# Dilated attention in a hybrid decoder layer: four PSUM banks for the projections, partial sums loaded one turn ahead, and half of the gated rows loaded behind the attention

## The edit

- Projection tiles go round four banks: tile t lies in bank t % 4 and waits for the freeing of tile t - 4. ScalarE and VectorE read the same banks (six places where % 3 becomes % 4, two of them shown).
- The two loads of partial sums of a block leave SP in the turn after its projection, at the end of that turn, instead of two turns after it and ahead of the load for z. Their waits go with them.
- The transposing load of rows for z is issued in every second turn of dilation 1, for blocks 0 to 7; the loads of blocks 8 to 15 follow at the end of the attention's program on SP. Four semaphores, one for each token group, take the place of one, and `dve_z` waits at the first "g" tile of each token group for its four loads.

```diff
@@ SIGNALS
-    "u_st0", "u_st1", "u_in", "g_zero", ...
+    "u_st0", "u_st1", "u_in0", "u_in1", "u_in2", "u_in3", "g_zero", ...
@@ sp_attention
+    def other_groups(J):
+
+        if J == 0:
+            for k in range(3):
+                sp.wait_ge(s["st_out%d" % k], 16 * len(range(k, 32, 3)))
+        if J >= 3:
+            sp.wait_ge(s["pv"], 4 * (32 + J - 3) + 4)
+        for nat, dd in ((m.nat4, 4), (m.nat16, 16)):
+            sp.dma_start(out=nat[J % 3].rearrange("p b e -> p (b e)"),
+                         in_=m.scr[dd][J * 128:(J + 1) * 128, :]).then_inc(s["nat_in%d" % (J % 3)], 16)
+
+    def gated_rows(J):
+        sp.dma_start_transpose(out=m.ubT[:, J], in_=m.scru[J * 128:(J + 1) * 128, :]).then_inc(s["u_in%d" % (J // 4)], 16)
+
     for i, a, b, c, e in iterations():
         if e is not None:
             out_columns(e)
         if 1 <= i <= NB:
             key_columns(ALLB[i - 1])
-        if b is not None and b.d == 1 and not b.halo:
-            if b.J == 0:
-                for k in range(3):
-                    sp.wait_ge(s["st_out%d" % k], 16 * len(range(k, 32, 3)))
-            if b.J >= 3:
-                sp.wait_ge(s["pv"], 4 * (32 + b.J - 3) + 4)
-            for nat, dd in ((m.nat4, 4), (m.nat16, 16)):
-                sp.dma_start(out=nat[b.J % 3].rearrange("p b e -> p (b e)"),
-                             in_=m.scr[dd][b.J * 128:(b.J + 1) * 128, :]).then_inc(s["nat_in%d" % (b.J % 3)], 16)
         if a is not None and a.d == 1 and not a.halo:
             if a.J == 0:
                 sp.wait_ge(s["k_mm"], last.n + 1)
                 sp.wait_ge(s["v_mm"], last.n + 1)
                 sp.wait_ge(s["u_st0"], 128)
                 sp.wait_ge(s["u_st1"], 128)
-            sp.dma_start_transpose(out=m.ubT[:, a.J], in_=m.scru[a.J * 128:(a.J + 1) * 128, :]).then_inc(s["u_in"], 16)
+            if a.J % 2 == 0:
+                gated_rows(a.J // 2)
         if c is not None and c.d != 1:
...
+        if 1 <= i <= NB and ALLB[i - 1].d == 1 and not ALLB[i - 1].halo:
+            other_groups(ALLB[i - 1].J)
+    for J in range(8, NT):
+        gated_rows(J)
@@ attn_project
-    if tile >= 3:
-        who, count = FREED_BY[tile - 3]
+    if tile >= 4:
+        who, count = FREED_BY[tile - 4]
         pe.wait_ge(s[who], count)
     for c in range(8):
-        mm = pe.matmul(m.banks[tile % 3], lhsT=m.hsrc(b.L0, 128, b.d, c), rhs=W[:, c, :], start=(c == 0), stop=(c == 7))
+        mm = pe.matmul(m.banks[tile % 4], lhsT=m.hsrc(b.L0, 128, b.d, c), rhs=W[:, c, :], start=(c == 0), stop=(c == 7))
...
@@ dve_z
     v.wait_ge(s["ua_in0"], 128)
     v.wait_ge(s["ua_in1"], 128)
-    v.wait_ge(s["u_in"], 256)
     for k, (tg, which, fc) in enumerate(Z_TILES):
+        if which == "g" and fc == 0:
+            v.wait_ge(s["u_in%d" % tg], 64)
         v.wait_ge(s["sz"], k + 1)
```

More of the change, by code:

```diff
@@ L347 @@
     "st_out0", "st_out1", "st_out2", "nat_in0", "nat_in1", "nat_in2",
-    "u_st0", "u_st1", "u_in", "g_zero", "w2part", "negb", "wglr", "glr_ps", "glr", "glrd", "glrb", "glrc", "lgt_ps", "ef",
+    "u_st0", "u_st1", "u_in0", "u_in1", "u_in2", "u_in3", "g_zero", "w2part", "negb", "wglr", "glr_ps", "glr", "glrd", "glrb", "glrc", "lgt_ps", "ef",
     "sp", "cum", "nr", "ek", "eq", "dec", "k_ps", "q_ps", "ktT", "qtT", "kt_ps", "ktk", "kd_in0", "kd_in1", "kd_in2", "kd_in3", "gt_ps", "gt", "s_ps", "u0", "sb0",
@@ L975, in act_turns @@
                 act.wait_ge(s["ssq"], a.n + a.m - 1)
-            act.activation(out=m.sqs[(a.n + a.m) % 2], in_=m.banks[a.kt % 3], func=AF.Square, scale=0.125).then_inc(
+            act.activation(out=m.sqs[(a.n + a.m) % 2], in_=m.banks[a.kt % 4], func=AF.Square, scale=0.125).then_inc(
                 s["sqk"], 1)
@@ L984, in act_turns @@
                 act.wait_ge(s["pv"], 4 * OWN_THROUGH[a.n - 6])
-            act.activation(out=m.V[a.n % 7][:, :, 0:64], in_=m.banks[a.vt % 3].rearrange("p (h e) -> p h e", e=64),
+            act.activation(out=m.V[a.n % 7][:, :, 0:64], in_=m.banks[a.vt % 4].rearrange("p (h e) -> p h e", e=64),
                            func=AF.Copy).then_inc(s["v_free"], 1)
@@ L994, in act_turns @@
             act.wait_ge(s["ssq"], a.n + a.m)
-            act.activation(out=m.sqs[(a.n + a.m + 1) % 2], in_=m.banks[a.qt % 3], func=AF.Square, scale=0.125).then_inc(
+            act.activation(out=m.sqs[(a.n + a.m + 1) % 2], in_=m.banks[a.qt % 4], func=AF.Square, scale=0.125).then_inc(
                 s["sqq"], 1)
@@ L1272, in norm_tile @@
     def norm_tile(n_tile, tile, n, w, done):
-        bank = m.banks[tile % 3].rearrange("p (h e) -> p h e", e=64)
+        bank = m.banks[tile % 4].rearrange("p (h e) -> p h e", e=64)
         x = n_tile % 2
```

## What the kernel has to compute

```python
h = rmsnorm(x) * g
qA, kA, vA, zA, qB, kB, vB, aB, zB, gA, gB = split(h @ W_in)
# A: for each group, keys and queries are normalised per head, partly rotated,
#    and every query sees 129 keys of its residue class (dilation d)
o_g, max_g, den_g = strided_window_attention(q_g, k_g, v_g)
w_g = den_g * exp(max_g - max over groups)
attn = sum_g(w_g * o_g) / sum_g(w_g)
y_a  = (attn * silu(zA)) @ W_projA
y_b  = (headnorm(gla(qB, kB, vB, aB)) * silu(zB)) @ W_projB
x = x + (sigmoid(gA) * y_a + sigmoid(gB) * y_b) @ W_out
x = x + (p @ W_ple) * sigmoid(rmsnorm(x) * g_ple @ W_ple_gate)
```

## Baseline

| | us |
|---|---|
| median of 3 runs | 1239.74 (1238.27 to 1239.79) |
| the profiled execution | 1239.93 |
| its span, on core 7, the slowest | 1238.4 |
| spans of the eight cores | 1223.1 to 1238.4 |
| PE busy in the span | 1107.5 (89%) |
| DVE, ACT, POOL busy | 694.0, 589.2, 78.6 |

### Its profile

The page is one execution under the profiler, slowest core; times in us unless marked ns, Lnnn a source line. Parts: engine busy times, 40 slices in busy tenths (PEclk is TensorE's granted clock), DMA queues, the critical chain, the costliest instruction groups (busy, mean ns, idle before and its releaser), DMA issues.

```text
span 1238.4 us, 22747 instructions; the slowest of 8 cores (1223.1 to 1238.4 us)
## 1 busy us (share of the span) xinstructions
PE 1107.5 (89%) x6604; PEld 555.9 (45%) x6604; DVE 694.0 (56%) x1351; ACT 589.2 (48%) x1371; POOL 78.6 (6%) x121
## 2 busy tenths in 40 slices
PE   2676998888778999989999889959999999999998
PEld 1333554444445566544544344424444444444443
DVE  3889536566855566565555655624433333337765
ACT  2677537767744555555666545533331211124422
POOL 1000001000010000000000000030001211000011
PEclk9899999999999999999999999989999999999999
DMA  8665205511055412345325888690035585009733
GB/s 202 152 153 154 77 13 80 88 39 40 28 88 84 65 41 51 53 74 98 75 53 74 133 133 123 113 146 5 1 102 65 69 102 68 1 7 212 163 128 121
DMA packets 184904, 107.63 MB, mean 87 GB/s; under 512 B 147664, under 2 KB 172496, under 8 KB 184784
## 3 DMA queue, kind: packets, MB, share of 16 engines
q1 hardware_dynamic: 131312, 63.67, 24.9%
q0 software_dynamic: 53472, 42.51, 21.3%
HBM read 91.30 MB, written 16.84 MB: 87 GB/s over the span
## 4 chain that ended last, share of the span: by engine, by line
PE 59%; DVE 13%; DMA 9%; ACT 8%; issue 8%; SPq 1%; DVEq 1%; ACTq 1%; POOL 0%; POOLq 0%
PE bank L501 14%; PE bank L881 9%; PE bank L841 7%; DMA kqT<-kqn 4%; PE bank L917 4%; PE bank L898 4%; PE bank L876 4%; DMA nat<-scr 3%; PE bank L689 2%; PE bank L874 2%; PE bank L653 2%; PE bank L525 2%; ACT ubb L1098 2%; DMA Wgl<-w_in 1%; DVE kqn L1283 1%
## 5 line engine op out<-in xcount | busy, mean ns | idle before, releaser
L501 PE MATMUL bank<-wbuf,hTo 128*128 128x512 bf16 x1152 | 269.0, 382 | 9.6 <-DVE kqn L1283 9.3
L501 PEld LDWEIGHTS bank<-wbuf,hTo 128*128 128x128 bf16 x1152 | 127.8, 119 | 112.5 <-issue 19.2
L1006 ACT ACTIVATE PT<-bank 128x512 bf16<-128x512 f32 x192 | 104.3, 596 | 57.8 <-PE bank L527 57.4
L881 PE MATMUL bank<-hTo,wfc 128*128 128x512 bf16 x512 | 120.9, 379 | 0.0
L1168 ACT ACTIVATE sg<-bank 128x512 f32<-128x512 f32 x64 | 38.2, 597 | 152.0 <-PE bank L881 152.0
L1269 DVE TENSOR_REDUCE ssq<-sqs 128x8 f32<-128x512 f32 x117 | 79.8, 682 | 44.1 <-ACT sqs L995 41.0
L501 PE MATMUL bank<-wbuf,hTh 128*128 128x512 bf16 x336 | 80.9, 384 | 9.0 <-DVE kqn L1283 9.0
L841 PE MATMUL bank<-hTo,wbuf 128*128 128x512 bf16 x384 | 84.7, 383 | 0.2 <-issue 0.2
L1282 DVE TENSOR_TENSOR tr<-bank,rs 128x128 f32<-128x128 f32 x117 | 34.1, 291 | 90.2 <-ACT rs L955 89.9
L881 PEld LDWEIGHTS bank<-hTo,wfc 128*128 128x128 bf16 x512 | 50.1, 98 | 60.4
L1588 DVE TENSOR_TENSOR sg<-bank,sg 128x512 f32<-128x512 f32 x32 | 22.1, 691 | 85.3 <-ACT sg L1168 85.3
(11 more groups left out here) (213 smaller groups left out, 1970.1 us busy)
## 6 DMA issues: line engine op xcount, KB each, us to landing
wbuf<-w_in POOLq DMA_DIRECT2D x26, 512.0 KB, 6.1
xt<-xs SPq DMA_DIRECT2D x16, 512.0 KB, 4.8
xr<-xs SPq DMA_DIRECT2D x16, 512.0 KB, 4.4
out<-of POOLq DMA_DIRECT2D x16, 512.0 KB, 2.9
scr<-ost SPq DMA_DIRECT2D x32, 130.0 KB, 2.2
nat<-scr SPq DMA_DIRECT2D x32, 130.0 KB, 4.1
ubst<-xs SPq DMA_DIRECT2D x8, 512.0 KB, 3.9
U<-xs SPq DMA_DIRECT2D x8, 512.0 KB, 5.4
```

Source lines behind the costliest of these rows:

```text
L501: mm = pe.matmul(m.banks[tile % 3], lhsT=m.hsrc(b.L0, 128, b.d, c), rhs=W[:, c, :], start=(c == 0), stop=(c == 7))
L881: mm = pe.matmul(B[2 * p + 1], lhsT=wt[:, goff + c, :], rhs=m.hTo[:, c, tok], start=(c == 0), stop=(c == 7))
L1006: act.activation(out=m.PT[e % 4], in_=m.banks[4 + which], func=AF.Exp, scale=0.125).then_inc(s["ex"], 1)
```

## A guess before measuring

PE is nearly always busy in the attention, so time comes only from its idle gaps: 6 + 6 + 11.5 + 5.5 = 29 us off 1239.93 gives 1211, taken as 1212 for core 1; range 1202 to 1227.

## Timing with the edit

Run time went down by 2.4%.

The changed kernel takes 1209.65 us in the median (1209.48 to 1213.03, four runs). Beside runs of the kernel before on the same chip the ratio is 0.9762, with a 95% interval of 0.974 to 0.9785: 2.4% faster. In its profiled execution core 1 is the slowest, with a span of 1208.1 us against 1238.4.

A forecast was written before the change was run, and what follows sets the result against it.

The forecast's parts named there:

- Four banks, early: Dilation 16 beside weight loads, 340 to 425 us: fewer bank waits and earlier keys gain 6 us (1.3 to 9.5).
- the two first waits: First two of seven bank waits between 340 and 425, 2.9 us before two overlapping loads: counted as no gain.
- Four banks, dilation 4: Dilation 4, 536 to 690 us: of 6.6 us of bank waits, 6 are gained (3.5 to 7.6).
- Sums one turn ahead: Dilation 1, 690 to 806 us: waits for partial sums go, 11.5 us gained (7 to 14).
- one stretch at half speed: Dilation 1, 713.60 to 717.00, PE at 1.2 GHz behind a gap: full clock there saves 1.7 us.
- Rows for z: Sixteen transposing loads, eight moved behind the attention: cost 0, at the worst 4 us of margin; no gain counted.
- The drain: End of attention, 806 to 834 us: block 14's products run while the last keys land, gaining 5.5 us (2 to 7.5).
- Which core sets the end: Core 1, losing less to partial sums, ends 3 to 6 us higher than core 7 and sets the time.
- the landing does not follow the load: Rival, dilation 16: keys do not wait for the weight load's end; only 1.3 us gained there, 1217 us, chance 0.20.
- the bank wait moves on: Rival: scores or the fourth bank wait for the same DVE work; bank gains only 1.3 and 1.5, 1221 us, chance 0.14.
- keys bound dilation 1: Rival: the keys' round takes 8.8 us a turn, so early partial sums gain only 1; 1222 us, chance 0.10.
- Late rows for z: Slower rival: VectorE waits in z; decides from 9.7 us a transfer, about 1248 us at 12 each, chance 0.04.

The follow-up runs named there:

- e1: The kernel before with only the four projection banks in place of three: ratio 0.9916 to the kernel before.
- e2: The kernel before with only the partial-sum loads issued one turn ahead: ratio 0.9874 to the kernel before.
- e4: The changed kernel with all sixteen loads of rows for z back at one a turn: ratio 0.977 to the kernel before.
- e3: The kernel before with only the loads of rows for z moved, every second turn and behind the attention: ratio 0.9999 to the kernel before.
- e8: The changed kernel with all sixteen loads of rows for z behind the attention: ratio 0.9782 to the kernel before.
- e5: The changed kernel with POOL's weight loads for the next stage held until the last keys are scaled: ratio 0.9706 to the kernel before.
- e9: The kernel before, three banks, with dilation 16's six weight loads released three blocks later, beside halo blocks' keys: ratio 0.9897 to the kernel before.

## Looking back

### Why the prediction was right, and where not

1212 was forecast and 1209.65 came, inside the range and the right way. From core 7 before to core 1 after, the first product for z moves from 833.74 to 802.87, 30.9 us.

```profile
833.74 2.75 PE L841 MATMUL bank<-hTo,wbuf 128*128 128x512 bf16 x6
```

The first scores start 0.1 earlier, and the stretches give 7.3 (A), 6.1 (B and C), 14.2 (D) and 3.1 (E and block 15's turn), where the sum had 6, 6, 11.5 and 5.5. The span shrinks by 30.3, as what follows is 0.6 longer. Two terms came out larger, one smaller.

- **Four banks, early: mechanism right, term too small.** 6 was taken; the path gave 7.3, the four cores 8.3 in the mean. The landing follows the load's end in every pair looked at, and the two first waits, counted as no gain, did stay. What the sum had at nothing is the scores' wait for keys: within A it was 1.2 us in three gaps and is gone (the 1.1 us that stay are the first scores', ahead of A). With the five bank waits, 6.6 us, that is 7.7.
- **Four banks, dilation 4: right in size, not all of it where it was looked for.** 6 taken, 6.1 found, and e1 alone has as much; but 3.9 of it lie in B, whose bank waits were 3.1 us, and only 2.2 in C, whose bank waits were 4.5. That what PE gains in dilation 4 mostly stays holds for half of it: PE now waits there for ScalarE's exponentials, eight times and 1.7 us in all from 425 to 663, where core 7 before had no such wait from 425 to 690.
- **Sums one turn ahead: right on the cores' mean, low on the path.** 11.5 taken; D shrinks by 11.1 in the mean and by 14.2 against core 7, the slowest in D before (130.1; core 3 had 123.4). Of the mean e2 gives 9 and e4, with the banks too, 10.8. Of the 14.2, 11.3 are idle time of PE and 3.0 busy time for the same 917 instructions, where the sum had 1.7 for one stretch at half speed; what the rest of the 3.0 is stays open. The added waits on SP cost nothing that a view shows.
- **Rows for z: right at 0**, as far as the intervals tell (2.5 us in e3, 3.5 in e4). e8 shows that the margin was wide: 1.7 us a load against the 9.7 from which it would have decided.
- **The drain: the failed term.** 5.5 was taken, 3.1 came on the path (5.3 in the mean of the four cores: on 5 and 7 the last keys landed after 9.2 and 9.7 us). The step that failed is that the scaling would still end where it did, at 822.02. On the path the keys of this drain are later within it than before: in turn 69 they leave 6.50 us after its start (778.96) where it had been 5.23 (806.74), and are scaled 10.51 us after the issue where it had been 9.70. That is 1.3 + 0.8 = 2.1 us, and with it 5.5 becomes 3.4. The late issue is core 1's alone: on cores 3, 5 and 7 the keys leave after 5.2 us, as on all four before. The longer way to the scaling is not: 11.25, 9.30 and 9.80 us there, 10.2 in the mean of the four against 8.9 before. e5 shows that the keys land late because of the twelve loads beside them; what delays the issue on core 1, and why the landing takes longer than before, no run shows. The gap of 3.96 us was forecast as 3 to 5; the half-speed turn behind it was priced at 1 and cost 1.2.
- **Which core sets the end: right name, by luck.** Core 1 was put 3 to 6 us behind core 7 since it lost less to partial sums. In D it did gain less (11.3 us, core 7 14.3), but in A it gained more (10.7, core 7 7.8), which the sum had not looked at. It comes out last in this execution by 0.4 us: core 3 has its first product for z at 802.96, later than core 1. In the other three executions cores 0, 2 and 2 are the slowest.

The rivals: that the landing does not follow the load falls with e9. The Trainium skill (DMA: Bandwidth & Descriptors, section Queues, rings and completion order) has each engine change between queue rows packet by packet, by which, as an estimate, keys beside a load would take about twice their 3.1 us wherever they start. The rows differ from that: 3.98 when issued 2.9 us behind the load, and 7.7 when 0.37 behind, for a halo block's keys, which are half as large; both land 0.5 to 1.1 us behind the load. The measurement decides. That the bank wait moves on holds for the gaps ahead of the first scores (e1) and in part for dilation 4, not for A. That keys bound dilation 1 is not seen, with turns of 7.84 but for two of 8.5 on core 1. Late rows for z would need six times the measured spacing.

Left open: E is 16.4 in the change and 15.0 to 15.2 in e2, e4 and e8. Whether the moved rows do that or the profiles' spread (15.1 to 17.6 over the four cores of the change, 14.2 to 16.2 in e4), no run here tells.

### What to carry to other kernels

Ask of every wait for a bank what made its owner late: here it was a short transposition that landed only with a long load, and moving that load by three blocks (e9) did in stretch A what a fourth bank does. When a gap goes, work out anew when the next thing in line is issued, not only when it used to land; a drain in which all loads start at once needs the one short transfer on the path to go first (e5, one wait, 0.56%). Price moved transfers by their spacing when issued in a row, and not by their latency one after the other (e8).

### What the runs showed of the hardware

- A transposition of keys issued 0.4 to 2.9 us behind a 512 KB load ends with it: the keys landed 0.5 us (issued 0.37 behind the load, e9) to 1.1 us (issued 1.9 behind, the kernel before) after it. The load landed after 7.6 us in the first case, and after 5.9 in the second.
- Beside several loads it is worse: the last keys landed 10.4 us after their issue in the drain with twelve, and after 3.1 when these were held back (e5).
- Sixteen transposing loads issued in a row leave 1.7 us apart, though each takes 3.4 us or more to land.
